# Hybrid decoder step with expert retrieval: the sample's second w_out half in eight alternating transfers, the score blocks in another order, and the second head routed between the first rows

## Chip, cores, metric

The kernel runs on one core of one Trainium2 chip. The metric is the device time of one execution in microseconds (us). In the profile the engines are PE (TensorE), PEld (its weight loads), DVE (VectorE), ACT (ScalarE), POOL (GpSimd) and SP (SyncE, which here only issues transfers). SP's transfers go over queue q1, POOL's over q0; both are carried out by the same 16 DMA engines.

## What is computed

One layer of a decoder for a prompt of 256 tokens and for a sample group of 32 tokens (8 sequences of 4), with shared weights, all in float32. Cut to what matters:

```python
z = x @ w_in                       # HGRN2 heads and NSA heads
x = LN(alpha*x + concat(hgrn(z), nsa(z)) @ w_out)
x = LN(alpha*x + mem_attend(x))    # 4-head cross-attention, 256 memory tokens
q = (x @ peer_w_q).reshape(n, 8, 2, 128)              # PEER: 8 heads, two halves
s = einsum('nhcd,hckd->nhck', q, sub_keys)            # scores against 2 x 128 keys
s1, i1 = top_k(s[:, :, 0], 16); s2, i2 = top_k(s[:, :, 1], 16)
top_s, j = top_k(s1[..., :, None] + s2[..., None, :], 16)   # 16 experts per head
e = 128 * i1[...] + i2[...];  gate = softmax(top_s)
h = gelu(u_tab[e] . x);  y = sum(gate * h * v_tab[e])  # 128 rows of u and v per token
x = LN(alpha*x + y)
```

The last stage fetches 128 rows of 4 KB from peer_u and 128 from peer_v for each of the 288 tokens.

## The kernel before

**Tiles.** The tokens lie in three tiles: prompt tile 0 and 1 (128 tokens each) and tile 2 (the 32 sample tokens). The engines' programs are written out by hand, one function per engine in `layer_kernel`, and meet at semaphores. Results of PE go through eight PSUM banks in a fixed order: each result is a job with a key, such as `("pq", t, q)`. `filled(eng, key)` waits until PE has written it, `evacuated` until it has been copied out.

**Expert stage.** The experts are worked off in NSTEP = 288 steps, 9 groups of PICK = 32: group g holds two heads (32 experts) of one prompt tile, 4 groups per tile; group 8 is the sample's. One step is one expert for 128 tokens: POOL gathers `u` (128 rows, 0.5 MB) with the indices Ei, DVE multiplies it with x and sums (L1327), which gives hidden values `hcur` and frees the slot (`u_free`). There are USLOTS = 6 slots for u and VSLOTS = 10 for v. After a group ACT takes the gelu, DVE forms w4 (k == 1 of the next group), PE transposes it (L1820, at k == 2), DVE spreads it into wz (L1341, at k == 3), and PE multiplies four gathered v rows at a time (L1836, `m = n - PICK - 5`, so first at step 37) and then frees the v slots (`v_done`). The value gather needs turned indices ETi: PE transposes E4 (L1815), DVE casts them into ETi (L1349, in group 0 at step 12). POOL interleaves the value gathers of steps 16 to 25 for the first 10 v slots; from step 42 on one v gather follows each u gather, and one that reuses a slot waits for `v_done`.

**Who moves the steps.** On DVE, ACT and PE the expert stage is a generator (`peer()`), and `stream.upto(n)` runs it to step n. Other work lies between: the list SIDE gives side jobs with a first and last step, STEP is the resulting due step of each job, and `pace(eng, key)` runs the stream to STEP[key] before a job is waited for or begun. A stream therefore stands still while its engine is inside a side job or waits there. POOL's program has its own due steps: cmp_at for the pages of the compressed caches (40, 42, 50 and then 4 steps after their predecessors' jobs), key_at and val_at.

**Routing.** `experts(g, first, count)` is the DVE work that makes indices from scores: two rounds of max, max_index and match_replace per list (`best16`), sums, again best16, and the arithmetic of the index. It is a generator too; each `yield` ends a piece of work, and `peer()` takes some `next(route)` in each step. Group 0 is routed in two halves: head 0 (`experts(0, 0, 1)`) raises e_half, upon which POOL gathers rows 0 and 1; head 1 (`experts(0, 1, 1)`) raises e_ready, which POOL wants at row 16. Both run through before the first row, at L1590 to L1595, and `mem_max(1)` of the cross-attention of tile 1 follows. Then come step 0, `mem_weighted(1)`, and `residual("mw", 1)`, whose jobs have step 13, and `norm`.

**Score blocks.** `quad(t, q)` on PE makes the scores of group 4*t+q in three jobs: pq (x2T times a quarter of peer_w_q), pqT (transposes), ps (times the keys); ACT copies each out before the next. QUADS is their order. The quarters of peer_w_q lie in wbuf 0 (q = 0), 2 (q = 1), 1 (q = 2) and 0 again (q = 3): the transfer of q = 2 (group 19 of W_GROUPS) waits for mw(1,1) to have used wbuf 1, that of q = 3 (group 20) for pq(1,0). x2T of tile 1 is turned after the norm of tile 1.

**Sample's weights.** `by_quarters` on PE reads them from two buffers wside[0] and wside[1], each [128, 4, 1024]; `side_weights(n)` on SP loads them. The second half of w_out needs its rows in another order: partitions 0 to 63 take rows 512 to 767, partitions 64 to 127 rows 768 to 1023, in two transfers of 1 MB (L642 to L644). SP issues them when spv(1) is filled, with the first half in one transfer before and the norm's rows `lnps` behind.

```python
for g in range(2):
    rows = src[512 + 256 * g:768 + 256 * g, :].rearrange("(j d) n -> d j n", d=64)
    sp.dma_start(dst[64 * g:64 * g + 64, :, :], rows).then_inc(done, 16)
```

Of the kernel before, what the change touches and what calls it, by code (L numbers as in the profile page):

```python
# [184 lines left out]
QUADS = [(0, 0), (0, 1), (0, 2), (1, 0), (1, 1), (1, 2), (0, 3), (1, 3)]  # L185
# [9 lines left out]
    ([("att", 2), ("kE", 2)], 90, 91),  # L195
    ([("oin", 2), ("ost", 2)], 93, 94),
    ([("US", b) for b in range(N_SAMPLE)], 95, 99),
    ([("gs", 0), ("gs", 1), ("sc4", 0)], 100, 100),
    (key_jobs(0, 0), 101, 102), (key_jobs(0, 1), 103, 104), ([("oT", 2), ("spcT", 0)], 105, 105),
    (key_jobs(0, 2), 106, 107), ([("imp", 0), ("skT", 0, 0, 2), ("skT", 0, 1, 2)], 108, 109),  # L200
    (key_jobs(0, 3), 110, 111), ([("impj", 0)], 112, 112), ([("skT", 0, 2, 2), ("skT", 0, 3, 2)], 113, 114),
    (score_jobs(0), 115, 116), ([("sc4", 1)], 118, 118),
    ([("spT", 0, k) for k in range(4)], 122, 124), ([("spv", 0)], 128, 128),
    (key_jobs(1, 0), 128, 129), ([("spcT", 1), ("spvT", 0)], 130, 132),
    (key_jobs(1, 1), 132, 133), ([("imp", 1), ("skT", 1, 0, 2), ("skT", 1, 1, 2)], 134, 135),
    (key_jobs(1, 2), 136, 137), (key_jobs(1, 3), 138, 139), ([("impj", 1)], 139, 139),
    ([("skT", 1, 2, 2), ("skT", 1, 3, 2)], 140, 141),
    (score_jobs(1), 142, 143),
    ([("spT", 1, k) for k in range(4)], 149, 151), ([("spv", 1)], 154, 154), ([("spvT", 1)], 157, 157),
    ([("wop", c) for c in range(2)], 160, 160), ([("wo", 2, c) for c in range(2)], 161, 161),  # L210
    ([("x1T", 2, c) for c in range(2)], 166, 166),
    ([("mqp", c) for c in range(2)], 168, 168), ([("mqs", c) for c in range(2)], 169, 169), ([("mqT",)], 170, 170),
    ([("smkT", b, q) for b in range(4) for q in range(4)], 172, 183), ([("sms", 0)], 186, 186),
    ([("smpT", 0)], 190, 190), ([("smo", 0, k) for k in range(2)], 192, 193),
    ([("smkT", 4, q) for q in range(4)], 195, 197), ([("smoT", 0, k) for k in range(2)], 198, 198),
    ([("smkT", b, q) for b in range(5, 8) for q in range(4)], 199, 207), ([("sms", 1)], 210, 210),
    ([("smpT", 1)], 214, 214), ([("smo", 1, k) for k in range(2)], 216, 217), ([("smoT", 1, k) for k in range(2)], 219, 219),
    ([("mwp", c) for c in range(2)], 223, 223), ([("mw", 2, c) for c in range(2)], 224, 224),
    ([("x2T", 2, c) for c in range(2)], 229, 229),
    ([("skeyTs", q) for q in range(4)], 230, 231),  # L220
    ([("pqp", c) for c in range(2)], 231, 231), ([("pqs", c) for c in range(2)], 232, 232),
    ([("pqp", c) for c in range(2, 4)], 234, 234), ([("pqs", c) for c in range(2, 4)], 235, 235), ([("pqTs",), ("pss",)], 237, 238),
# [2363 lines left out]
```

## Time and profile before

| | |
|---|---|
| median of 3 runs | 1323.2 us (1322.02 to 1329.27) |
| profiled execution: its own time | 1328.25 us |
| its span, first to last instruction | 1326.5 us |
| mean granted clock of TensorE | 0.81 |
| busy: PE, PEld, DVE, ACT, POOL | 64%, 33%, 54%, 17%, 50% |
| moved by DMA | 428.5 MB, mean 323 GB/s |
| u gathers (L844) on POOL | 288, 1047 ns each |
| DVE's product with u (L1327) | 288, 1224 ns each |
| matmuls of v (L1836) | 1104, 887 ns each |
| share of POOL's gather queue q0 of 16 engines' span | 62.3% |
| share of SP's queue q1 | 23.6% |

The table is from one profiled execution. "L1327" is line 1327 of the kernel. A stretch of the timeline is read by four numbers: how long each engine was busy, TensorE's granted clock (1.00 is 2.4 GHz, 0.50 is 1.2 GHz), the share of time in which the DMA engines were busy (it can come out slightly over 1), and the GB/s they moved. Idle time of an engine is shown with what ended it; "issue" means that the profile shows no wait for another engine.

### The profile page before, as it was taken

How to read it: one execution, taken by the hardware profiler on the slowest of the kernel's cores; microseconds unless marked ns; L12 is line 12 of the kernel's file. 1: busy time of each engine (PE TensorE's matmuls, PEld its weight loads, DVE VectorE, ACT ScalarE, POOL GpSimd, SP SyncE). 2: the span in 40 equal slices, each digit the busy share in tenths (PEclk: the TensorE clock that was granted, in tenths of full speed). 3: DMA queues.
4: the chain of work that ended last, by engine and by line, in shares of the span. 5: the costliest groups of instructions: out<-in, count | busy, mean ns of one | idle time of the engine just before them, and what ended most of it. 6: DMA issues, size and time to landing. Idle time of an engine off the chain costs nothing.

```text
span 1326.5 us, 12915 instructions
## 1 busy us (share of the span) xinstructions
PE 845.0 (64%) x4547; PEld 436.6 (33%) x4547; DVE 721.3 (54%) x1816; ACT 224.6 (17%) x433; POOL 659.3 (50%) x631
## 2 busy tenths in 40 slices
PE   7999899998857878778544543265444334523344
PEld 5666654545523355455312211022031111100000
DVE  1233673215995944656984783496276253764431
ACT  2211441111302233120111110121121011100000
POOL 4000100000566677666677776457565455577772
PEclk9999899999979989997776767677687677656578
DMA  6874233741699899999999999999999999999995
GB/s 217 215 219 128 72 127 97 284 158 64 204 361 403 310 410 411 408 383 400 347 381 409 409 407 358 372 411 410 415 410 407 404 394 409 358 371 374 391 380 235
DMA packets 145055, 428.52 MB, mean 323 GB/s; under 512 B 26080, under 2 KB 33696, under 8 KB 141664
## 3 DMA queue, kind: packets, MB, share of 16 engines
q0 software_dynamic: 87168, 318.82, 62.3%
q1 hardware_dynamic: 57824, 108.89, 23.6%
q8 instruction: 37, 0.61, 0.2%
q14 instruction: 26, 0.21, 0.0%
HBM read 420.74 MB, written 6.52 MB: 322 GB/s over the span
## 4 chain that ended last, share of the span: by engine, by line
PE 35%; DMA 25%; POOL 23%; issue 9%; DVE 4%; ACT 2%; SPq 0%; POOLq 0%; DVEq 0%; ACTq 0%
PE banks L1896 18%; DMA u<-in_peer_u,Ei 12%; POOL v L844 11%; POOL u L844 11%; DMA v<-in_peer_v,ETi 8%; PE banks L1836 4%; PE banks L1903 2%; DMA wbuf<-in_w_in 2%; DMA ws<-in_peer_w_q 2%; DVE u L1327 1%; DMA wbuf<-in_peer_w_q 1%; POOL slv L844 1%; ACT subg L1101 1%; PE banks L2060 1%; DVE sstate L1627 1%
## 5 line engine op out<-in xcount | busy, mean ns | idle before, releaser
L1327 DVE CUSTOM_DVE_ANT_0 u<-u,xt 128x1024 f32<-128x1024 f32 x288 | 351.8, 1224 | 324.8 <-DMA u<-in_peer_u,Ei 321.3
L844 POOL DMA_INDIRECT u<-in_peer_u,Ei x288 | 301.4, 1047 | 393.0 <-DVE Ei L1304 191.9
L1836 PE MATMUL banks<-v,wz 128*32 128x512 f32 x1104 | 210.7, 887 | 288.8 <-DMA v<-in_peer_v,ETi 253.4
L844 POOL DMA_INDIRECT v<-in_peer_v,ETi x276 | 303.8, 1101 | 109.2 <-issue 85.2
L1836 PEld LDWEIGHTS banks<-v,wz 128*32 128x32 f32 x1104 | 42.2, 141 | 394.6 <-issue 374.0
L859 POOL TENSOR_TENSOR z<-z,par 128x512 f32<-128x512 f32 x2 | 2.5, 1292 | 123.7 <-ACT zs L995 123.7
L2266 PE MATMUL banks<-subT,w1s 128*128 128x252 f32 x256 | 59.2, 388 | 5.9 <-issue 4.5
L1896 PE MATMUL banks<-wbuf,x2T 128*128 128x512 f32 x112 | 51.8, 617 | 14.6 <-DMA wbuf<-in_peer_w_q 11.9
L1896 PE MATMUL banks<-wbuf,memT 128*128 128x512 f32 x128 | 55.9, 593 | 0.0
L2266 PEld LDWEIGHTS banks<-subT,w1s 128*128 128x128 f32 x256 | 48.7, 194 | 18.7 <-issue 11.4
L1896 PE MATMUL banks<-wbuf,xT 128*128 128x512 f32 (+1 forms) x128 | 49.7, 546 | 1.5 <-DMA wbuf<-in_w_in 1.5
L1896 PEld LDWEIGHTS banks<-wbuf,x2T 128*128 128x128 f32 x112 | 21.7, 199 | 42.9 <-issue 42.9
L1896 PEld LDWEIGHTS banks<-wbuf,memT 128*128 128x128 f32 x128 | 24.1, 190 | 28.9 <-issue 28.7
L1896 PEld LDWEIGHTS banks<-wbuf,xT 128*128 128x128 f32 x128 | 24.1, 190 | 25.9 <-issue 22.4
L1903 PE MATMUL banks<-xT,wbuf 128*128 128x288 f32 x128 | 31.6, 408 | 0.0
L1896 PE MATMUL banks<-wbuf,mixT 128*128 128x512 f32 x64 | 27.9, 594 | 1.6 <-issue 1.6
L1896 PE MATMUL banks<-wbuf,mixTm 128*128 128x512 f32 x64 | 27.9, 594 | 1.4 <-issue 1.4
L1896 PE MATMUL banks<-wbuf,x1T 128*128 128x512 f32 x64 | 28.0, 592 | 0.0
L2254 PE MATMUL banks<-cst,subg 128*128 128x128 f32 x128 | 18.3, 298 | 14.4 <-ACT subg L1101 14.4
L504 ACT ACTIVATE KTm<-banks 128x512 f32<-128x512 f32 x32 | 16.8, 602 | 61.0 <-PE banks L2474 61.0
L1903 PEld LDWEIGHTS banks<-xT,wbuf 128*128 128x128 f32 x128 | 24.2, 190 | 8.2 <-issue 1.7
L941 ACT ACTIVATE gcur<-hcur 128x32 f32<-128x32 f32 x9 | 2.1, 229 | 137.5 <-DVE hcur L1327 137.4
(459 smaller groups left out, 1260.6 us busy)
## 6 DMA issues: line engine op xcount, KB each, us to landing
wbuf<-in_w_in SPq DMA_DIRECT2D x4, 2048.0 KB, 15.8
wbuf<-in_peer_w_q SPq DMA_DIRECT2D x4, 2048.0 KB, 10.2
mck<-in_cache_mem_k SPq DMA_DIRECT2D x8, 1024.0 KB, 17.7
mcv<-in_cache_mem_v SPq DMA_DIRECT2D x8, 1024.0 KB, 13.0
ws<-in_peer_w_q SPq DMA_DIRECT2D x4, 2048.0 KB, 19.9
u<-in_peer_u,Ei POOLq DMA_INDIRECT x288, 9.9
v<-in_peer_v,ETi POOLq DMA_INDIRECT x276, 10.0
wbuf<-in_w_mem_k SPq DMA_DIRECT2D x2, 2048.0 KB, 8.4
```

Of the source, the lines that this page charges most:

```text
L504: ins = nc.scalar.activation(dst, src, ACT.Copy, scale=1.0 if scale is None else scale)
L844: return nc.gpsimd.indirect_dma_start(out=dst, out_offset=None, in_=table, in_offset=bass.IndirectOffsetOnAxis(ap=index, axis=0)).then_inc ...
L859: nc.gpsimd.tensor_tensor(gate, gate, bc(hng[0:n], 1, H), ALU.mult).then_inc(s_gz, 1)
L1101: nc.scalar.copy(subg[:, :, :, :], sub[f % 3][:, :].rearrange("p (s g d) -> p g s d", s=16, g=2)).then_inc(s_sorted, 1)
L1327: v.tensor_tensor_reduce(out=uslot[n % USLOTS][:, :], in0=uslot[n % USLOTS][:, :], in1=xt[:, g // 4, :], scale=1.0, scalar=0.0, op0=ALU.mu ...
L1627: ins = v.scalar_tensor_tensor(out=sstate[:, b, h, :], in0=sstate[:, b, h, :], scalar=dec[:, h, NCH + b:NCH + b + 1], in1=bank(key)[:, P * ...
L1836: ins = mm(psum[32 * j:32 * j + 32, c, :], wz[:, o % 2, i, j, :], vbuf(m + j)[:, GW * c:GW * c + GW], start=first, stop=last)
L1896: ins = mm(o[0:n, 0:w], xs[:, k, t0:t0 + n], wt[:, k, 0:w], start=(k == 0), stop=(k == KC - 1))
L1903: ins = mm(o[:, 0:n], wt[:, k, cols:cols + P], xs[:, k, 0:n], start=(k == 0), stop=(k == KC - 1))
L2060: ins = mm(o[:, K * i:K * i + K], qn[r, h % 4, t0:t0 + P], kn[r, br, 0:K], start=True, stop=True)
L2254: ins = tr(o[:, P * m:P * m + P], rows[:, D * g:D * g + D].rearrange("p (k c) -> p c k", c=8)[:, c, :], ident)
L2266: ins = mm(split(o[:, 0:4 * NCB], NCB), w1s[:, n, :], part, start=(n == 0), stop=(n == 15))
```

## The change

1. `side_weights` loads the second half of the sample's w_out in eight transfers of 256 KB (64 partitions, 4 KB each) that alternate between partitions 0 to 63 and 64 to 127; S_DMAS follows.
2. The order of the score blocks becomes (0,0), (0,1), (1,0), (1,1), (0,2), (1,2), (0,3), (1,3): those of tile 1's first two quarters come ahead of tile 0's third. x2T of tile 1 moves from step 18 to 17 and now precedes all of them. All side jobs behind come 4 steps earlier, with POOL's fetches (cmp_at) and DVE's `affine(1)`.
3. Of the first group, only head 0 is routed before the first row. Head 1 is routed inside the steps: 9 pieces before row 0, 5 before each of rows 1 to 4. Steps 0 to 2 come before `mem_max(1)`, step 3 before `mem_weighted(1)`. PE's transpose of E4 for group 0 moves from step 1 to 12, DVE's cast to ETi from step 12 to 14, the start of group 1's routing from step 4 to 6.
4. The sample's routing (group 8) starts in step 13 of group 7 with 5 pieces a step and ends in step 22 (before: 17, 6, 24).

```diff
-QUADS = [(0, 0), (0, 1), (0, 2), (1, 0), (1, 1), (1, 2), (0, 3), (1, 3)]
+QUADS = [(0, 0), (0, 1), (1, 0), (1, 1), (0, 2), (1, 2), (0, 3), (1, 3)]
 SIDE = [
...
     ([("mw", 1, c) for c in range(2)], 13, 13),
-    (quad_jobs(0, 2), 15, 15), ([("x2T", 1, c) for c in range(2)], 18, 18),
-    (quad_jobs(1, 0), 22, 23), (quad_jobs(1, 1), 28, 29), (quad_jobs(1, 2), 34, 34),
-    (quad_jobs(0, 3), 38, 38), (quad_jobs(1, 3), 42, 43),
-    *cmp_jobs(46),
+    ([("x2T", 1, c) for c in range(2)], 17, 17),
+    (quad_jobs(1, 0), 19, 20), (quad_jobs(1, 1), 23, 24), (quad_jobs(0, 2), 27, 28), (quad_jobs(1, 2), 33, 33),
+    (quad_jobs(0, 3), 36, 36), (quad_jobs(1, 3), 39, 40),
+    *cmp_jobs(42),
...
-S_DMAS = [2 if key == ("w_out", 0, 1) else 1 for key in S_GROUPS]
+S_DMAS = [8 if key == ("w_out", 0, 1) else 1 for key in S_GROUPS]
...
-                for g in range(2):
-                    rows = src[512 + 256 * g:768 + 256 * g, :].rearrange("(j d) n -> d j n", d=64)
-                    sp.dma_start(dst[64 * g:64 * g + 64, :, :], rows).then_inc(done, 16)
+                for j in range(4):
+                    for g in range(2):
+                        row = 512 + 256 * g + 64 * j
+                        sp.dma_start(dst[64 * g:64 * g + 64, j, :], src[row:row + 64, :]).then_inc(done, 16)
...
-        cmp_at = [40, 42, 50] + [STEP["subT", (f - 3) // 4, (f - 3) % 4, 0] + 4 for f in range(3, 8)]
+        cmp_at = [36, 38, 46] + [STEP["subT", (f - 3) // 4, (f - 3) % 4, 0] + 4 for f in range(3, 8)]
...
         root(4, s_lnv, s_lnr, small[:, 170:190], P)
-        copy_quad(act, 0, 2, 2)
         copy_turned(act, "x2T", x2T[1], [1])
-        for n, (t, q) in enumerate(QUADS[3:]):
-            copy_quad(act, t, q, n + 3)
+        for n, (t, q) in enumerate(QUADS[2:]):
+            copy_quad(act, t, q, n + 2)
...
                 g, k = n // PICK, n % PICK
+                if n == 0:
+                    route = experts(0, 1, 1)
+                if n < 5:
+                    for _ in range(5 if n else 9):
+                        next(route, None)
+                if n == 5:
+                    for _ in route:
+                        pass
...
-                if k == (10 if g else 12) and g < NGRP:
+                if k == (10 if g else 14) and g < NGRP:
...
-                    start, last, each = (17, 24, 6) if g == NGRP - 2 else (4, 20, 3)
+                    start, last, each = (13, 22, 5) if g == NGRP - 2 else (4 if g else 6, 20, 3)
...
         for r in range(2):
             copy_first(dve, r)
-            for _ in experts(0, r, 1):
-                pass
+        for _ in experts(0, 0, 1):
+            pass
+        stream.upto(3)
         mem_max(1)
...
-        stream.upto(1)
+        stream.upto(4)
         mem_weighted(1)
         residual("mw", 1)
         norm(1, small[:, 170:190], s_lnv, s_lnr, 4, None, None, s_ln)
-        stream.upto(44)
+        stream.upto(40)
         affine(1)
...
-                if k == (8 if g else 1) and g < NGRP:
+                if k == (8 if g else 12) and g < NGRP:
...
         by_tile("mw", "w_mem_o", 1)
-        quad(0, 2, 2)
         pace(pe, ("x2T", 1, 0))
         turn("x2T", xt, [1], s_ln)
-        for n, (t, q) in enumerate(QUADS[3:]):
-            quad(t, q, n + 3)
+        for n, (t, q) in enumerate(QUADS[2:]):
+            quad(t, q, n + 2)
```

The remaining lines of SIDE, from the compressed keys to the sample's scores, are the same jobs with both steps lowered by 4.

## Rows read from the trace of the kernel before

**Rows 1.** The page, part 2: busy tenths in 40 slices of the span

```profile
DMA  6874233741699899999999999999999999999995
GB/s 217 215 219 128 72 127 97 284 158 64 204 361 403 310 410 411 408 383 400 347 381 409 409 407 358 372 411 410 415 410 407 404 394 409 358 371 374 391 380 235
```

**Rows 2.** Length; PE, PEld, DVE, ACT, POOL busy; granted clock, DMA share, GB/s

```profile
335.00:375.00 40.00, 32.30 (x126) 18.82 (x125) 37.73 (x116) 10.50 (x22) 23.27 (x18) 0.99 0.73 234
375.00:430.00 55.00, 37.16 (x115) 18.26 (x116) 36.97 (x76) 12.48 (x24) 38.58 (x35) 0.88 1.03 405
430.00:460.00 30.00, 25.57 (x113) 10.97 (x112) 27.08 (x80) 5.05 (x8) 20.46 (x17) 0.94 0.86 298
815.00:840.00 25.00, 10.41 (x49) 2.05 (x50) 4.85 (x14) 0.60 (x1) 10.00 (x11) 0.57 1.04 292
1135.00:1250.00 115.00, 40.32 (x231) 9.30 (x233) 68.51 (x158) 4.22 (x6) 87.86 (x81) 0.59 0.98 368
```

**Rows 3.** POOL in order of time: start, length, instruction, idle before and releaser

```profile
333.85 1.06 POOL L844 DMA_INDIRECT u<-in_peer_u,Ei  x1 [191.89 <-DVE Ei L1304]
...
366.88 1.34 POOL L844 DMA_INDIRECT u<-in_peer_u,Ei  x1 [0.30 <-issue]
372.71 0.94 POOL L844 DMA_INDIRECT v<-in_peer_v,ETi  x1 [4.50 <-issue]
...
435.91 1.90 POOL L844 DMA_INDIRECT v<-in_peer_v,ETi  x1 [1.41 <-PE banks L1836]
```

**Rows 4.** The gather of row 0 alone: from issue to landing

```profile
DMA to landing us min/median/max: 4.3/4.3/4.3
```

**Rows 5.** DVE in order of time, same columns

```profile
332.90 0.48 DVE L1261 MAX8 tv<-sc 128x8 f32<-128x128 f32 x2
...
343.14 1.41 DVE L1566 TENSOR_REDUCE small<-banks 128x2 f32<-128x512 f32 x2
...
344.79 1.23 DVE L1327 CUSTOM_DVE_ANT_0 u<-u,xt 128x1024 f32<-128x1024 f32 x1
...
369.72 0.84 DVE L1349 CAST ETi<-banks 32x32 int32<-32x32 f32 x4
...
371.97 1.41 DVE L1226 SCALAR_TENSOR_TENSOR xt<-xt,banks 128x512 f32<-128x512 f32 x2
...
430.93 1.23 DVE L1341 TENSOR_TENSOR wz<-banks,cst 128x1024 f32<-128x1024 f32 x1 [5.54 <-PE banks L1820]
```

**Rows 6.** POOL's gathers grouped, 335 to 375 us: busy, mean ns, idle before

```profile
L844 POOL DMA_INDIRECT u<-in_peer_u,Ei x17 | 22.3, 1313 | 12.2 <-DVE hcur L1327 7.6 <-issue 4.6
```

**Rows 7.** PE in order of time

```profile
383.89 9.20 PE L1896 MATMUL banks<-wbuf,x2T 128*128 128x512 f32 x16 [11.95 <-DMA wbuf<-in_peer_w_q]
...
396.30 1.04 PE L1889 MATMUL banks<-cst,xt 128*128 128x128 f32 x8
399.99 7.10 PE L1896 MATMUL banks<-wbuf,x2T 128*128 128x512 f32 x16 [2.65 <-issue]
...
410.25 7.03 PE L1896 MATMUL banks<-wbuf,x2T 128*128 128x512 f32 x16
```

**Rows 8.** ACT in order of time

```profile
348.40 0.60 ACT L504 ACTIVATE pqst<-banks 128x512 f32<-128x512 f32 x1 [1.56 <-PE banks L1896]
```

**Rows 9.** A stretch of 5 us in which the halves of w_out arrive

```profile
820.00:825.00 5.00, 3.31 (x20) 0.60 (x16) 1.59 (x4) 0.00 (x0) 2.82 (x3) 0.50 1.03 257
```

**Rows 10.** The prompt's w_out: stretches of 2 us

```profile
106.00:108.00 2.00, 2.00 (x22) 1.88 (x21) 1.40 (x3) 0.00 (x0) 0.00 (x0) 1.00 1.05 407
110.00:112.00 2.00, 2.00 (x6) 0.95 (x5) 1.93 (x9) 0.00 (x0) 0.00 (x0) 1.00 1.06 212
```

**Rows 11.** A stretch of 5 us in which the sample's states are updated

```profile
635.00:640.00 5.00, 2.45 (x18) 1.83 (x17) 4.96 (x15) 0.20 (x1) 4.11 (x3) 0.50 0.86 258
```

**Rows 12.** Stretches of 5 us around PE's idle time

```profile
370.00:375.00 5.00, 1.95 (x5) 0.57 (x3) 4.70 (x15) 0.00 (x0) 1.88 (x2) 0.95 0.63 189
380.00:385.00 5.00, 1.11 (x2) 0.62 (x3) 4.83 (x15) 0.00 (x0) 3.84 (x3) 0.50 1.03 406
```

More of the change, by code:

```diff
@@ L190 @@
     ([("mw", 1, c) for c in range(2)], 13, 13),
-    (quad_jobs(0, 2), 15, 15), ([("x2T", 1, c) for c in range(2)], 18, 18),
-    (quad_jobs(1, 0), 22, 23), (quad_jobs(1, 1), 28, 29), (quad_jobs(1, 2), 34, 34),
-    (quad_jobs(0, 3), 38, 38), (quad_jobs(1, 3), 42, 43),
-    *cmp_jobs(46),
[L195 to L222, printed above, removed]
+    ([("x2T", 1, c) for c in range(2)], 17, 17),
+    (quad_jobs(1, 0), 19, 20), (quad_jobs(1, 1), 23, 24), (quad_jobs(0, 2), 27, 28), (quad_jobs(1, 2), 33, 33),
@@ new lines @@
+    (quad_jobs(0, 3), 36, 36), (quad_jobs(1, 3), 39, 40),
+    *cmp_jobs(42),
+    ([("att", 2), ("kE", 2)], 86, 87),
+    ([("oin", 2), ("ost", 2)], 89, 90),
+    ([("US", b) for b in range(N_SAMPLE)], 91, 95),
+    ([("gs", 0), ("gs", 1), ("sc4", 0)], 96, 96),
+    (key_jobs(0, 0), 97, 98), (key_jobs(0, 1), 99, 100), ([("oT", 2), ("spcT", 0)], 101, 101),
+    (key_jobs(0, 2), 102, 103), ([("imp", 0), ("skT", 0, 0, 2), ("skT", 0, 1, 2)], 104, 105),
+    (key_jobs(0, 3), 106, 107), ([("impj", 0)], 108, 108), ([("skT", 0, 2, 2), ("skT", 0, 3, 2)], 109, 110),
@@ new lines @@
+    (score_jobs(0), 111, 112), ([("sc4", 1)], 114, 114),
+    ([("spT", 0, k) for k in range(4)], 118, 120), ([("spv", 0)], 124, 124),
+    (key_jobs(1, 0), 124, 125), ([("spcT", 1), ("spvT", 0)], 126, 128),
+    (key_jobs(1, 1), 128, 129), ([("imp", 1), ("skT", 1, 0, 2), ("skT", 1, 1, 2)], 130, 131),
+    (key_jobs(1, 2), 132, 133), (key_jobs(1, 3), 134, 135), ([("impj", 1)], 135, 135),
+    ([("skT", 1, 2, 2), ("skT", 1, 3, 2)], 136, 137),
+    (score_jobs(1), 138, 139),
+    ([("spT", 1, k) for k in range(4)], 145, 147), ([("spv", 1)], 150, 150), ([("spvT", 1)], 153, 153),
@@ new lines @@
+    ([("wop", c) for c in range(2)], 156, 156), ([("wo", 2, c) for c in range(2)], 157, 157),
+    ([("x1T", 2, c) for c in range(2)], 162, 162),
+    ([("mqp", c) for c in range(2)], 164, 164), ([("mqs", c) for c in range(2)], 165, 165), ([("mqT",)], 166, 166),
+    ([("smkT", b, q) for b in range(4) for q in range(4)], 168, 179), ([("sms", 0)], 182, 182),
+    ([("smpT", 0)], 186, 186), ([("smo", 0, k) for k in range(2)], 188, 189),
+    ([("smkT", 4, q) for q in range(4)], 191, 193), ([("smoT", 0, k) for k in range(2)], 194, 194),
@@ new lines @@
+    ([("smkT", b, q) for b in range(5, 8) for q in range(4)], 195, 203), ([("sms", 1)], 206, 206),
+    ([("smpT", 1)], 210, 210), ([("smo", 1, k) for k in range(2)], 212, 213), ([("smoT", 1, k) for k in range(2)], 215, 215),
+    ([("mwp", c) for c in range(2)], 219, 219), ([("mw", 2, c) for c in range(2)], 220, 220),
+    ([("x2T", 2, c) for c in range(2)], 225, 225),
+    ([("skeyTs", q) for q in range(4)], 226, 227),
+    ([("pqp", c) for c in range(2)], 227, 227), ([("pqs", c) for c in range(2)], 228, 228),
@@ L223 @@
+    ([("pqp", c) for c in range(2, 4)], 230, 230), ([("pqs", c) for c in range(2, 4)], 231, 231), ([("pqTs",), ("pss",)], 233, 234),
     ([("yfold", c) for c in range(2)], NSTEP + 40, NSTEP + 40),
```

## The prediction

> **What bounds the kernel now.** I read the page's 40 slices first [rows 1]. From about a quarter of the span on, the DMA engines are 90% busy or more in nearly every slice, and they move about 410 GB/s. That is the expert stage: 288 gathers of peer_u and 288 of peer_v, 0.5 MB each, with the sample's weights and caches among them. Where a stage is bound by transfers, removing a wait of PE, DVE or POOL is worth only the DMA time that it had left empty. So I next read stretches by their GB/s [rows 2], and count as loss of a stretch its length times (1 - GB/s / 410). From 335 to 375 us, 234 GB/s: 17.2 us lost. From 375 to 430, 405: under 1. From 430 to 460, 298: 8.2. From 815 to 840, 292: 7.2, at a DMA share of 1.04, so the engines are busy and yet slow. From 1135 to 1250, 368 at 0.98: 11.8. The change works on the first four of these, and moves the side work of the rest.
>
> All my times are in the profiled execution: span 1326.5, its own time 1328.25. The median shown is 1323.2, 0.996 of it. A measurement of this kernel can tell about 0.5% (6.6 us) from no change.
>
> **Part 1, the second head between the first rows.** The first half of the indices is ready at 333.0; POOL gathers row 0 at 333.85 and it lands 4.3 us later, at 338.2 [rows 3, 4]. DVE meanwhile routes the second head, 332.9 to 343.2, 10.3 us in 25 steps of the generator (0.41 each), takes the maxima, and reaches row 0 at 344.8 [rows 5]. After the change row 0 comes behind 9 of these steps, at 336.6, but must wait for its landing: DVE idles 1.6, ends row 0 at 339.4, row 1 (5 steps and 1.15 us) at 342.6, row 2 at 345.8, the maxima at 347.4 (before 344.8), row 3 at 350.6. The gathers of rows 6 to 9 leave some 5 us sooner. It does not last: rows 3 to 12 hold the same DVE work, and POOL is slow there, since 17 u gathers take 1.31 us each plus 0.30 [rows 6], against 0.94 in quiet. In the trace a gather is long just where DVE runs the routing's short operations. The Trainium skill ("SBUF — State Buffer", Who interferes with whom) says that DVE's two-port modes shut GpSimd out while it writes descriptors; by that rule moving the routing only moves the slow gathers. I take gather 16 where it was, at 366 to 367: zero for this half.
>
> The price stands behind it. The first value gather needs the turned indices, which DVE casts at step 12, at 369.7, ahead of the residual of tile 1 at 372.0 [rows 5]. It left at 372.7, behind the end of mw(1,1) [rows 3, 7]. Now the cast is at step 14, and mw has step 13, so DVE does residual and norm first, then rows 13 and 14. The maxima, 2.6 us late, hold up ACT's exps and with them its copy of the queries of block (0,1), at 348.4 before: by 1.0 (ACT idled 1.56 ahead of it [rows 8]) to 2.6, and I take 1.5. PE's mw then ends at 373.5 and not 372.0. The first half of the residual is done by then; its other half (0.7) and the norm (3.3, as 371.97 to 376.7 less 1.4) end at 377.5, and two rows (2.3), three routing steps (1.2) and the cast (0.84) give 381.9. **The first value gather is 9.2 us late**, and POOL's u gathers stand behind it. What DMA has in that time: the tail of the u gathers (to about 371.5) and 2 MB of peer_w_q, issued at 373.5 (5.1 us at 410). Before, 370 to 383.5 held 4.4 MB (5 us at 189 GB/s, 8.5 at 406 and more [rows 12]); now it holds 0.6 of tail, 2.1 of weights and 0.1 of values, 2.8. Loss: 1.6 MB, **+4.0 us**. Ends: 0 (if POOL's early gathers refill it) and +9.2.
>
> **Part 2, the order of the score blocks.** Before, PE stood idle from 372 to 383.9 for the weights of the third block [rows 7]. The new order goes from the norm straight to x2T of tile 1 (3.7 us from the transposes at 396.3 to the next block at 400.0) and block (1,0), at 381.2, whose weights are there. Four blocks at 10.2 us (410.25 to 420.43) and 2.2 us for one block at the lower level of TensorE's clock (9.20 against 7.03: after the idle time before 383.9 the granted clock was 0.50, 1.2 of 2.4 GHz [rows 12]) end at 424.2. Here lies the one wait on PE: DVE stood from 425.3 to 430.9 for wz, waiting for PE's transpose L1820 [rows 5], since PE was inside block (1,2). Behind that wait POOL ran out of free slots, the first value matmuls came late, value gather 10 left at 435.9, and DMA ran dry [rows 2, 3].
>
> Now the steps. DMA is full again from 383.1 and works off 10 value and 26 u gathers, two pages (2 units each) and 2 MB of peer_w_q (4): 44 units at 1.29 us, until 440. DVE was at row 35 by 425.4 (430.93 less its wait); by part 1 it comes there 4 us later, with w4 turned by PE at 425.7, in front of block (0,3). The wz ends by 430.6 at the latest and not at 432.2, and the 5.5 us wait is gone. Late next is value gather 10: its slot needs PE's step 37, which comes only behind block (0,3), at 436.2, and some 2.3 us of matmuls: 438.5 (before 435.9). That is just ahead of the end of DMA's backlog at 440, so it is covered, and the cover is thin. Left of the 8.2 us are some 3, POOL filling its slots again beside the routing of group 2. **-5.2 us**; ends: 0 and -8.2. The blocks end some 9 us sooner, so the w1s load is sooner too, beside full DMA queues: 0.
>
> **Part 3, w_out in eight transfers.** 2 MB go to 128 partitions (one transfer), 2 MB to halves. While the halves run, DMA moves 257 GB/s in a stretch of its full share [rows 9]. Does alternating pieces let both halves run at once? The nearest rows are the prompt's own w_out: 1 MB to all partitions at 407 GB/s, then lower half, upper half, 512 KB each, at 212 [rows 10]: back to back, nothing shared. The new pieces are 256 KB, in rows of 4 KB, and lie beside gathers, which let engines drift apart. The ends are 0 and -7.2; I take **-1.5**, near the row, since a shorter piece hides a larger part behind such a drift. Six more issues keep SP busy a little longer; the norm rows behind them are wanted only after PE's matmuls on these weights: 0. The Trainium skill forbids even this gain: "DMA: Bandwidth & Descriptors", Rules for kernel authors, says of two transfers to the two partition halves: don't bother, they serialize. By it part 3 is 0 and the sum 1.5 higher. The trace agrees at 512 KB; no row shows 256.
>
> **Part 4, everything 4 steps earlier.** Each side job keeps its distance to the fetches, which move too (POOL's pages at 36, 38, 46; DVE's affine at 40). What shifts is where groups of 32 begin. The eight states (258 GB/s, DVE busy in 4.96 of 5 us [rows 11]) now end before the group's w4 and wz, 1.5 us of DVE: **-0.5**, ends +2 and -2, since the scores of the sample fall into the routing instead. The last group's routing comes at steps 13 to 22, from 17 to 24, 5 a step; POOL did not wait for its indices before: 0. Four rows more run in the last stage, where POOL limits: 8 gathers, each (1/368 - 1/410) of 0.5 MB, 0.15 us: +1.2, less 0.7 for the lighter steps: **+0.5**. Semaphores and constants: 0.
>
> **Sum:** +4.0 - 5.2 - 1.5 - 0.5 + 0.5 = -2.7, so 1325.6 for the profiled execution, times 0.9962: 1320.5.
>
> **Rivals.**
> A. Forecast: the head gains and loses about the same, the weights gain little. 1320.5, own range 1316 to 1326. Chance 0.50.
> B. The halves overlap in full: gathers interleave packet by packet, so 4-packet pieces never stay in step. -7.2 for -1.5: sum -8.4, 1314.8. For: DMA is busy at 1.04, so what is missing is balance, not work. Against: 212 at 512 KB. 0.20.
> C. The head gains more: the late value gather is covered (+1, the weights and the early u gathers fill DMA), and the 430 to 460 hole closes wholly (-8.2). Sum -8.7, 1314.6. For: in the hole every engine waits on one transpose. Against: POOL's slow gathers, which no order removes. 0.16.
> D. Slower: value gather 10 decides. If PE ends block (0,3) after DMA's backlog ends (beyond 440), for instance by the lower clock or a wait within the blocks, the hole stays at 8.2 and starts 2.6 us later, on top of part 1: +4.0 + 2.6 + 0.5 = +7.1, 1330.3. For: only 1.5 us of cover. Against: backlog is counted without the landing time of its last gathers. 0.09.
> E. The change doesn't do what it says in part 1: DVE waits for landings, nothing is gained or lost in slots, the value gather is no later in effect and parts 2 and 3 give 1 each. Within 2 us of before: 1321 to 1323. 0.05.
>
> **Numbers.** B and C lie more than 6.6 us below 1323.2: 0.36 faster. A and E: 0.55 the same. D: 0.09 slower. The range takes in A, B, C and E with what their terms leave open, and leaves out the low end of B and C together (-12 and below) and most of D: 1312.5 to 1328.5.
>
> **What would show it.** Right: first v gather of POOL near 382 and not 373, with DMA under 300 GB/s between 370 and 384; DVE's wait for L1820 at step 35 gone, 430 to 460 above 350 GB/s; the stretch of the halves still near 290 GB/s. Wrong in part 3 if that stretch shows 380 or more; wrong in part 1 if DMA stays full through 370 to 384, or if gather 16 leaves before 362; wrong in part 2 if POOL idles over 6 us before value gather 10. More than 4 us from stretches that I put at 0 (375 to 430, 460 to 600, 875 to 1125) would make the working wrong even where the time fits.

## The result, and the profile after

The changed kernel is slower. Its median is 1335.75 us (20 runs, 1325.3 to 1341.7) against 1326.53 us for the kernel before (20 runs): ratio 1.0069, 95% interval 1.005 to 1.0088, some 9.2 us. I had forecast 1320.5, in 1312.5 to 1328.5, and gave the slower side 9 in 100; against a kernel before of 1323.2 us, as I knew it, +9.2 would have been outside too. The profiled execution took 1335.18 us, its span 1333.4 (before 1328.25 and 1326.5): 6.9 us more in the pair of traces that is read here.

First the stretches of the changed kernel (columns as in [rows 2]: busy times, granted clock, DMA share, GB/s).

```profile
335.00:375.00 40.00, 34.52 (x123) 21.86 (x122) 31.54 (x94) 10.06 (x21) 19.02 (x16) 0.87 0.65 221
375.00:430.00 55.00, 39.25 (x112) 18.69 (x110) 36.61 (x83) 11.27 (x21) 30.64 (x29) 0.89 0.88 331
430.00:460.00 30.00, 24.40 (x90) 12.52 (x94) 22.41 (x58) 5.33 (x10) 19.58 (x17) 0.86 0.86 318
...
600.00:700.00 100.00, 57.98 (x368) 32.99 (x368) 77.64 (x221) 16.26 (x29) 74.98 (x65) 0.66 1.02 393
...
815.00:840.00 25.00, 6.62 (x32) 1.42 (x33) 4.50 (x7) 0.60 (x1) 7.72 (x9) 0.54 1.04 290
840.00:1000.00 160.00, 79.43 (x506) 34.95 (x505) 99.09 (x298) 31.39 (x58) 98.66 (x91) 0.71 1.01 402
...
1125.00:1250.00 125.00, 47.34 (x263) 11.03 (x263) 73.69 (x169) 6.58 (x10) 91.29 (x85) 0.65 1.00 382
```

By length times (1 - GB/s / 410), as in the prediction: 335 to 375 loses 18.4 us (17.2 before), **375 to 430 10.6 (0.7 before)**, 430 to 460 6.7 (8.2), 815 to 840 7.3 (7.2). The stretch that had been full is now the worst, and the three that the change was to mend are within 1.5 us of what they were. Two stretches moved by more than the prediction's terms for them; here are their rows in the kernel before, with that of 1125 to 1250:

```profile
600.00:700.00 100.00, 56.70 (x372) 32.44 (x370) 77.75 (x225) 14.01 (x28) 69.37 (x62) 0.72 1.00 376
...
840.00:1000.00 160.00, 80.59 (x490) 34.45 (x485) 104.72 (x317) 29.26 (x57) 99.98 (x93) 0.72 1.03 411
...
1125.00:1250.00 125.00, 46.73 (x258) 11.07 (x262) 72.49 (x164) 6.59 (x10) 88.79 (x82) 0.60 0.98 372
```

600 to 700 gained 4.1 us (376 to 393 GB/s), 840 to 1000 gave 3.5 back (411 to 402). The stretch from 1125 to 1250 lost 3.0 us less (372 to 382 GB/s), but all work lies some 7 us later there, so a fixed stretch does not hold the same work. So look at 375 to 430 in steps of 5 us, with the clock ahead of it:

```profile
350.00:355.00 5.00, 4.22 (x20) 3.80 (x18) 4.90 (x12) 1.66 (x3) 3.16 (x2) 0.50 0.33 90
355.00:360.00 5.00, 4.27 (x21) 3.94 (x20) 4.97 (x18) 0.85 (x3) 4.08 (x4) 0.52 0.75 231
...
370.00:375.00 5.00, 5.00 (x13) 2.19 (x12) 0.21 (x1) 0.00 (x0) 0.00 (x0) 1.00 0.00 0
375.00:380.00 5.00, 1.35 (x4) 0.28 (x2) 3.00 (x7) 0.20 (x1) 0.00 (x0) 1.00 0.36 125
380.00:385.00 5.00, 2.40 (x9) 2.03 (x10) 4.77 (x14) 2.90 (x8) 0.01 (x1) 0.53 0.78 296
385.00:390.00 5.00, 5.00 (x7) 1.88 (x7) 4.90 (x15) 0.00 (x0) 4.08 (x4) 0.50 0.50 139
390.00:395.00 5.00, 4.62 (x11) 1.67 (x9) 3.47 (x11) 0.35 (x1) 3.78 (x5) 0.95 0.93 346
```

Between 370 and 375 nothing is transferred at all, and DMA is full again only at 395. In [rows 12] it moved 189 from 370 to 375 and was full from 375 on. And PE ran at a granted clock of 0.50 from 350 to 360, the lower of its two levels (1.2 GHz), where it had been 1.00. POOL, in order of time (columns as in [rows 3]):

```profile
332.70 1.06 POOL L845 DMA_INDIRECT u<-in_peer_u,Ei  x1 [192.23 <-DVE Ei L1304]
...
364.71 0.93 POOL L845 DMA_INDIRECT u<-in_peer_u,Ei  x1 [0.30 <-issue]
384.99 0.94 POOL L845 DMA_INDIRECT v<-in_peer_v,ETi  x1 [19.36 <-DVE ETi L1357]
...
449.45 1.32 POOL L845 DMA_INDIRECT v<-in_peer_v,ETi  x1 [5.72 <-PE banks L1845]
```

The u gathers stop at 364.7, about where I left them. The first value gather is at 385.0, not 372.7 [rows 3] and not at my 381.9; counted from the first u gather it comes 52.3 us later, in the kernel before 38.9. Value gather 10 is at 449.5, not 438.5. DVE shows what the first one waited for:

```profile
345.27 1.41 DVE L1574 TENSOR_REDUCE small<-banks 128x2 f32<-128x512 f32 x2
...
369.52 0.69 DVE L1226 SCALAR_TENSOR_TENSOR xt<-xt,banks 128x512 f32<-128x512 f32 x1 [0.46 <-PE banks L1905]
376.46 0.69 DVE L1226 SCALAR_TENSOR_TENSOR xt<-xt,banks 128x512 f32<-128x512 f32 x1 [6.25 <-PE banks L1905]
...
379.50 0.81 DVE L1240 TENSOR_SCALAR xt<-xt,small 128x1024 f32<-128x1024 f32 x1
...
383.89 0.84 DVE L1357 CAST ETi<-banks 32x32 int32<-32x32 f32 x4
...
435.86 1.22 DVE L1349 TENSOR_TENSOR wz<-banks,cst 128x1024 f32<-128x1024 f32 x1
```

The two halves of the residual lie 6.25 us of waiting apart, then comes the norm, then two rows, then the cast into ETi, 14.2 us after it was in [rows 5]. On PE and ACT one sees why mw itself, and with it the second half of the residual, was late, and why value gather 10 was:

```profile
349.73 1.09 PE L2211 MATMUL banks<-cst,pqst 128*128 128x128 f32 x4 [2.57 <-ACT pqst L504]
...
356.09 5.57 PE L2186 MATMUL banks<-PTmp,mvt 128*128 128x128 f32 x32 [0.73 <-issue]
...
362.38 13.97 PE L1905 MATMUL banks<-wbuf,mixTm 128*128 128x512 f32 x32 [0.61 <-issue]
...
431.70 1.08 PE L2211 MATMUL banks<-cst,pqst 128*128 128x128 f32 x4 [6.53 <-ACT pqst L504]
...
435.41 0.42 PE L1829 MATMUL banks<-cst,w 128*128 128x128 f32 x1
...
447.23 1.92 PE L1845 MATMUL banks<-v,wz 128*32 128x512 f32 x16
```

```profile
348.99 0.60 ACT L504 ACTIVATE pqst<-banks 128x512 f32<-128x512 f32 x1
...
430.84 0.23 ACT L942 ACTIVATE gcur<-hcur 128x32 f32<-128x32 f32 x1 [10.60 <-DVE hcur L1335]
430.98 0.58 ACT L504 ACTIVATE pqst<-banks 128x512 f32<-128x512 f32 x1
```

mw (the row at 362.38; the row before it is mem_values, 5.57 us for work that took 3.81 in the kernel before) ends at 376.4 instead of 371.9. Later, ACT stood 10.60 us before the gelu of group 0, and its copy of block (1,2), which PE had done at 425.2, was queued behind: PE idled 6.53 us, ended block (0,3) at 447, and only then made the first value matmul (447.23).

### The profile page after: what moved, and what is told of

The parts are those of the page before. It is cut to its first block, busy times and chain, and to the rows that moved or that the text cites. A ratio compares the mean times of both kernels' runs of the same rounds, so it can differ in the third digit from the quotient of the medians.

```text
span 1333.4 us, 12923 instructions
## 1 busy us (share of the span) xinstructions
PE 852.4 (64%) x4547; PEld 446.3 (33%) x4547; DVE 722.4 (54%) x1816; ACT 228.5 (17%) x435; POOL 653.1 (49%) x631
## 4 chain that ended last, share of the span: by engine, by line
PE 34%; DMA 27%; POOL 22%; issue 8%; DVE 6%; ACT 2%; SPq 1%; POOLq 0%; DVEq 0%; ACTq 0%
PE banks L1905 15%; DMA u<-in_peer_u,Ei 11%; POOL v L845 11%; POOL u L845 10%; DMA v<-in_peer_v,ETi 9%; PE banks L1845 4%; PE banks L1912 2%; PE banks L2274 2%; DMA ws<-in_w_out 2%; DMA wbuf<-in_w_in 2%; DMA ws<-in_peer_w_q 2%; DVE u L1335 2%; DMA w2s<-in_cmp_v_w 1%; PE banks L1880 1%; PE banks L2186 1%
## 5 line engine op out<-in xcount | busy, mean ns | idle before, releaser
L845 POOL DMA_INDIRECT v<-in_peer_v,ETi x276 | 296.3, 1074 | 132.8 <-issue 80.1
L1226 DVE SCALAR_TENSOR_TENSOR xt<-xt,banks 128x512 f32<-128x512 f32 (+1 forms) x12 | 8.2, 683 | 39.3 <-PE banks L1905 37.6
```

Of the source, the lines that this page charges most:

```text
L845: return nc.gpsimd.indirect_dma_start(out=dst, out_offset=None, in_=table, in_offset=bass.IndirectOffsetOnAxis(ap=index, axis=0)).then_inc ...
L1226: release(dve, v.scalar_tensor_tensor(out=x, in0=x, scalar=ALPHA, in1=bank((name, t, c))[0:n], op0=ALU.mult, op1=ALU.add), (name, t, c), w ...
```

## The experiments

All ratios are to the kernel before on the same chip: medians of 7 to 12 runs of the one and 27 to 35 of the other. Each kernel has one profiled execution, and it need not be a typical one: those of p24_order_only (1334.11 us, its median 1321.71) and a_cast12 (1336.36, median 1326.09) were the slowest of their twelve. "Distance" is the time from POOL's first u gather to its first value gather; it is counted so because the first u gather itself lies anywhere from 329.8 to 334.9 us in the profiled executions.

**The change taken apart.** Three kernels each make one part of the change in the kernel before: p3_weights_only, p1_head_only (routing between rows, maxima after row 2, turn and cast at steps 12 and 14, group 1's routing from step 6), and p24_order_only (QUADS, SIDE, cmp_at, affine, the last group's routing). Their edits are those parts of the diff shown above, unaltered.

> The kernel before with the second half of w_out in eight alternating transfers and nothing else. Theory (alternating pieces still run one after the other): ratio to the kernel before 1.000, within 0.2%, and 815 to 840 us at about 290 GB/s as before (292). Rival (the pieces overlap and the loss went elsewhere in the changed kernel): 5 to 7 us less, ratio 0.995, that stretch at 380 GB/s or more.

Measured: 1324.33 against 1324.78 us, ratio 1.0020 (0.9994 to 1.0045). 815 to 840 us:

```profile
815.00:840.00 25.00, 9.01 (x38) 1.89 (x42) 5.39 (x12) 2.24 (x3) 8.37 (x10) 0.52 1.04 299
```

299 GB/s against 292, and 290 in the whole change. No gain, and the rival is excluded. In the changed kernel SP's eight issues take 5.0 us, and the pieces land in 22.6 us (median), while DMA moves 246 to 279 GB/s at full share (stretches of 2 us, 818 to 838). Alternating 256 KB pieces do not let the halves overlap; the Trainium skill's rule ("DMA: Bandwidth & Descriptors", Rules for kernel authors: they serialize) held at this size too.

> The kernel before with the second head routed between the first rows, the turn and the cast of the indices at steps 12 and 14, and nothing of the new block order. Theory (the late first value gather costs DMA time): first value gather at about 385 (372.7 before), ratio 1.003 to 1.007, that is +4 to +9 us. Rival 1 (the later gather is covered by the backlog that the earlier u gathers make): within 2 us, ratio 1.000 to 1.001. Rival 2 (only together with the new block order does it cost, since PE's blocks then end later): within 2 us here, and the loss shows in neither part alone.

Measured: 1335.3 against 1324.78, ratio 1.0077 (1.0045 to 1.0108), distance 48.3 (383.14 less 334.85). **The head part alone makes the whole loss.** Both rivals fall. My figure for the size was exceeded a little.

> The kernel before with the new order of the score blocks and every side job 4 steps earlier, the head and the weights left alone. Theory (block (0,3) at step 36 stands ahead of the first value matmuls at step 37, and value gather 10 waits for them): value gather 10 later than 436 although PE has the wz early; my figure is 440 to 444, ratio 1.000 to 1.004. Rival (with the early first value gather PE reaches the blocks in time and the order does what it was costed at): value gather 10 at or before 433, 5 us less than before, ratio 0.996.

Measured: 1321.71 against 1324.78, ratio 0.9979 (0.9957 to 1.0001), distance 38.9 as before. The order, with the side jobs' new steps (parts 2 and 4 together), is worth some 2.8 us, if anything. Of the two expectations neither holds whole. The time lies between them (1.000 and 0.996), and so does value gather 10, at 435.6, since PE turned w4 at once and then still did a block ahead of the first value matmuls:

```profile
422.97 0.27 PE L1819 MATMUL banks<-cst,w 128*128 128x128 f32 x1
423.08 7.03 PE L1895 MATMUL banks<-wbuf,x2T 128*128 128x512 f32 x16
430.89 0.63 PE L2201 MATMUL banks<-cst,pqst 128*128 128x128 f32 x4 [0.78 <-ACT pqst L504]
432.29 1.13 PE L2206 MATMUL banks<-skT,pqT 128*128 128x128 f32 x8 [0.78 <-ACT pqT L504]
433.35 1.92 PE L1835 MATMUL banks<-v,wz 128*32 128x512 f32 x16
```

ACT waits for the gelu's row here too (4.95 us), but the row is there by the time PE has finished block (1,2), so that PE loses nothing; in the changed kernel it came 5.7 us later than that. 600 to 700 us moves 392 GB/s in this kernel and 369 in the head part alone, so the 4 us gained there come from the order or from the side jobs that moved with it. That 700 to 815 moves 394 here (before 409) is no loss given back: the halves of w_out arrive earlier in this kernel, and the slow stretch that lay at 815 to 840 (292 GB/s in the kernel before) lies mostly ahead of 820, with 815 to 840 at 362.

```profile
805.00:820.00 15.00, 3.64 (x16) 0.68 (x16) 2.46 (x4) 0.00 (x0) 3.99 (x5) 0.50 1.03 253
```

**Block (0,3) behind the first value matmuls.**

```diff
-    (quad_jobs(0, 3), 36, 36), (quad_jobs(1, 3), 39, 40),
+    (quad_jobs(0, 3), 38, 38), (quad_jobs(1, 3), 40, 41),
```

> The changed kernel with block (0,3) at step 38 and (1,3) at 40 to 41 in place of 36 and 39 to 40, so that the first value matmuls (step 37) stand ahead of block (0,3) on PE. Theory (this place in PE's order makes value gather 10 late): value gather 10 at 439 to 442 in place of 449.5, 430 to 460 above 350 GB/s (318), 3 to 6 us less than the changed kernel, ratio to the kernel before 1.002 to 1.005. Rival (ACT's wait for the gelu ahead of its copy of block (1,2), or a wait for landings, sets it): value gather 10 stays within 2 us of 449.5 and the time within 2 us of the changed kernel, ratio 1.006 to 1.008.

Measured in the changed kernel: 1330.66 against 1324.78, ratio 1.0059 (1.0034 to 1.0085); value gather 10 at 442.9, distance to it from the first u gather 110.3 us in place of 116.8; 430 to 460 at 361 GB/s in place of 318. The mechanism is there (442.9 just outside my 439 to 442), the gain in time is not: 0.1% less than the changed kernel's 1.0069, within the uncertainty, where I expected 3 to 6 us.

> The kernel before with the new block order and the side jobs 4 steps earlier (ratio 0.998 when run with the blocks (0,3) and (1,3) at 36 and 39), now with block (0,3) at step 38 and (1,3) at 40 to 41. Head and weights as before. Theory (block (0,3) stands ahead of the first value matmuls on PE and holds value gather 10, 435.6 there): value gather 10 at 427 to 430, 430 to 460 at 380 GB/s or more (354 there), 2 to 4 us less than with block (0,3) at 36: ratio 0.994 to 0.997. Rival (the transfers' backlog covers it, and 430 to 460 is short because of POOL's long gathers beside DVE's routing): value gather 10 earlier, but the time within 1 us, ratio 0.997 to 0.999.

Measured in the order alone: 1322.87 against 1326.00, ratio 0.9969 (0.9945 to 0.9992), against 0.9979 with the block at 36. Value gather 10 at 434.1, not at 427 to 430: with the block out of the way PE waits for DVE's wz, and the first value matmuls take 3.64 us, not 1.92.

```profile
423.43 0.27 PE L1819 MATMUL banks<-cst,w 128*128 128x128 f32 x1
426.81 3.64 PE L1835 MATMUL banks<-v,wz 128*32 128x512 f32 x16 [3.10 <-DVE wz L1340]
```

430 to 460 is at 326 GB/s, lower than the 354 with the block at 36. So the theory failed in this kernel on both of its signs, and a gain over step 36 is not shown. Its ratio is the lowest of this study and its interval lies below 1, but it overlaps those of p24_order_only and a_mended.

**The place of the cast.** The same one line, in the changed kernel back to 12 and in the kernel before on to 14:

```diff
# in the changed kernel (a_cast12)
-                if k == (10 if g else 14) and g < NGRP:
+                if k == (10 if g else 12) and g < NGRP:
# in the kernel before (b_cast14)
-                if k == (10 if g else 12) and g < NGRP:
+                if k == (10 if g else 14) and g < NGRP:
```

> The changed kernel with that cast back at step 12. Theory (the cast's place): first value gather behind the end of mw at 376 to 377 (385.0 in the changed kernel), 4 to 8 us less than the changed kernel, ratio to the kernel before 0.999 to 1.003. Rival (late maxima and mw): ratio 1.005 to 1.008 as the changed kernel.

> The kernel before with the cast of the turned indices at step 14 in place of 12, and nothing else. It lays the cast behind the residual and the norm of tile 1. Theory (the cast's place alone makes the late value gather and the loss): first value gather at 380 to 382 (372.7 before), about 370 to 383 us short of transfers, ratio 1.003 to 1.007. Rival (the loss of the routing between the rows comes from the routing itself, by late maxima and a late mw): this run within 0.15% of the kernel before.

Measured, a_cast12: 1326.09 against 1326.00, ratio 0.9993 (0.9969 to 1.0017). **This line alone takes the loss away**, 0.76% with intervals apart. DVE casts ahead of the residual again, and the first value gather (distance 44.3) has no wait for it; mw's last matmul ended at 378.0, 0.8 us ahead:

```profile
334.50 1.06 POOL L845 DMA_INDIRECT u<-in_peer_u,Ei  x1 [191.89 <-DVE Ei L1304]
...
378.76 0.94 POOL L845 DMA_INDIRECT v<-in_peer_v,ETi  x1 [11.44 <-issue]
```

Measured, b_cast14: 1328.91 against 1326.00, ratio 1.0023 (1.0000 to 1.0047), distance 46.8, 375 to 430 at 346 GB/s. The gather is late (378.6, expected 380 to 382) and a loss appears, just at the lower edge of certainty, but it is a third of what the head part costs at a distance only 1.5 us greater.

**Both repairs together.**

> The changed kernel with the cast at step 12 and block (0,3) at step 38, (1,3) at 40 to 41. If the two causes add (cast 4 to 8 us, block (0,3) 1 to 5 us): ratio to the kernel before 0.995 to 1.000. If they hide each other: no better than the better of the two single repairs, 1.001 or more.

Measured: 1326.03 against 1326.00, ratio 1.0006 (0.9985 to 1.0028), distance 44.2. No better than the cast alone (0.9993); a second loss from block (0,3) that adds to the cast's does not show.

**The clock.** The maxima of the memory scores one row sooner, so that ACT's exps, and its copy for PE behind them, are sooner:

```diff
-        stream.upto(3)
+        stream.upto(2)
         mem_max(1)
```

> The changed kernel with the cast at step 12, and with the maxima of the memory scores after row 1 in place of row 2. The distance from the first u gather to the first value gather was 38.9 us in the kernel before, 52.3 in the changed one, 44.3 in the changed one with the cast at 12, where PE still ran at a granted clock of 0.5 to 0.6 from 350 to 360. Theory (PE's idle time of 2.57 us, waiting for ACT behind the late maxima, lowered the clock and made mw later): the clock stays at 1.0 there, the distance is 39 to 41, 1 to 3 us less than with the cast alone, ratio to the kernel before 0.996 to 0.999. Rival (the clock falls whatever the maxima do, or mw is late for another reason): distance 43 to 45, ratio 0.999 to 1.001.

Measured (with the cast at 12): PE's wait for the copy is 0.84 us, its clock 1.00, the distance 40.3.

```profile
346.62 0.63 PE L2211 MATMUL banks<-cst,pqst 128*128 128x128 f32 x4 [0.84 <-ACT pqst L504]
348.03 1.13 PE L2216 MATMUL banks<-skT,pqT 128*128 128x128 f32 x8 [0.78 <-ACT pqT L504]
```

```profile
350.00:355.00 5.00, 3.71 (x31) 3.51 (x32) 4.93 (x14) 1.65 (x3) 3.55 (x3) 1.00 0.42 117
355.00:360.00 5.00, 4.39 (x20) 2.50 (x19) 4.93 (x17) 2.10 (x4) 4.08 (x4) 1.00 0.89 293
```

The theory on the distance holds: 4 us of the lateness came from here, the wait and the clock together. The head part alone, whose clock did not fall in its profile, agrees: 48.3 against the changed kernel's 52.3. But the time is 1323.11 against 1323.86, ratio 1.0000 (0.9972 to 1.0029), where I expected 0.996 to 0.999: 4 us of lateness less bring no gain over the cast alone that shows, though the two intervals would hide one of 1 to 3 us and its profile lost 4.3 us less transfer time (table below).

**More u gathers ahead of the first value gather** (V_EARLY = 18 in place of 16, in the changed kernel).

> The changed kernel with the first value gather behind u gather 18 in place of 16 in POOL's program, and nothing else. Theory (the loss is DMA time without work, since POOL's u gathers stand behind the value gather): gathers 17 and 18 run from 366 to 370, 370 to 375 moves 150 GB/s or more (0 in the changed kernel), 2 to 3 us less than the changed kernel, ratio 1.004 to 1.005. Rival (the first value gather's time itself counts, not the work in the hole, as the value side has to catch up): within 1 us of the changed kernel, ratio 1.006 to 1.008.

Measured: 1334.89 against 1323.86, ratio 1.0069 (1.0041 to 1.0098): no gain, though the two gathers ran and the loads came into the hole. The hole did not vanish, it moved:

```profile
365.00:370.00 5.00, 5.00 (x13) 2.13 (x13) 2.26 (x9) 0.00 (x0) 0.94 (x1) 1.00 0.88 307
370.00:375.00 5.00, 3.99 (x10) 1.49 (x8) 0.87 (x2) 0.00 (x0) 0.00 (x0) 1.00 0.01 4
375.00:380.00 5.00, 1.96 (x8) 1.56 (x8) 4.43 (x11) 1.00 (x4) 0.00 (x0) 0.80 0.98 331
380.00:385.00 5.00, 2.79 (x4) 1.28 (x5) 4.80 (x18) 2.10 (x7) 2.06 (x2) 0.50 0.40 115
```

365 to 370 went from 229 to 307 GB/s, and then come 4, 331 (the load of peer_w_q) and 115. The distance stayed at 52.2. My figure of 150 GB/s from 370 to 375 was a miss. Over the 125 us from the first u gather the profile lost 35.1 us against the changed kernel's 37.5 (the measure of the table below), which the time does not show.

> The new block order with block (0,3) at step 38 (ratio 0.997 on its own) and the first value gather behind u gather 18. Head and weights as before. Before, 370 to 375 us moved 189 GB/s. Theory: that stretch rises to 350 or more, 1.5 to 2.5 us less, ratio 0.994 to 0.996. Rival (value gathers late by two places cost what the hole gives): ratio 0.996 to 0.999.

Measured: 1323.47 against 1323.86, ratio 0.9976 (0.9946 to 1.0006). From 370 to 375 it moved 317 GB/s (expected 350 or more). No gain over 0.9969 without it.

> The whole change with four repairs: cast at step 12, maxima after row 1, block (0,3) at step 38, first value gather behind u gather 18. If the routing of the second head between the rows is worth something once its costs are gone, this is faster than the new order without it (the run beside it): ratio 0.991 to 0.994. If it gives nothing (POOL's gathers are as long beside the routing wherever it stands): the same as that run within 0.15%, ratio 0.994 to 0.997.

Measured: 1322.31 against 1323.86, ratio 0.9980 (0.9960 to 1.0000), distance 40.2. The whole change with four repairs is faster than as made, by 0.9%, and within 0.05% of the run beside it, which has no routing between the rows. That routing gives nothing that shows once its costs are gone.

**How the cost grows with lateness.** The cast in the kernel before at steps 15 and 16 (no routing between rows), and the head part alone with the cast at 12:

> The kernel before with the cast of the indices at step 15, nothing else. At step 14 the first value gather came 46.8 us behind the first u gather (38.9 before) and the time rose by 0.23%. Theory 1 (the cost is small while other transfers cover it, and one for one beyond some 8 us): distance 48 to 50, ratio 1.004 to 1.006. Theory 2 (lateness costs little at any size, the routing between the rows costs the rest): ratio 1.002 to 1.003.

> The kernel before with the cast of the indices at step 16, nothing else. Theory 1: distance 50 to 53, as in the changed kernel (52.3), ratio 1.007 to 1.009. Theory 2: ratio 1.002 to 1.004.

> The head part alone (second head routed between the first rows, old block order, old weights), with the cast at step 12. Theory 1 (only the late value gather costs): distance 39 to 42, since the clock did not fall in the head part alone, ratio 0.999 to 1.002. Theory 2 (the routing between the rows costs of itself): ratio 1.004 or more at the same distance.

Measured, with the kernels above that have the cast or the maxima moved or one part alone, first those with the old order, then those with the new. "us" is the ratio's excess times 1326.5. "Lost" is the prediction's measure in the profiled execution, 125 us times (1 - GB/s / 410), over the 125 us from the first u gather, so that the same work is compared; its rounding is 0.2 us.

| kernel | routing between rows | order new | distance, us | ratio, interval | us | lost |
|---|---|---|---|---|---|---|
| before | no | no | 38.9 | 1 | 0 | 27.1 |
| p1_cast12 | yes | no | 43.1 | 1.0018 (0.9986 to 1.0050) | +2.4 | 30.5 |
| b_cast14 | no | no | 46.8 | 1.0023 (1.0000 to 1.0047) | +3.1 | 29.3 |
| p1_head_only | yes | no | 48.3 | 1.0077 (1.0045 to 1.0108) | +10.2 | 32.6 |
| b_cast15 | no | no | 49.1 | 1.0027 (0.9999 to 1.0055) | +3.6 | 32.0 |
| b_cast16 | no | no | 51.8 | 1.0052 (1.0021 to 1.0083) | +6.9 | 33.8 |
| p24_order_only | no | yes | 38.9 | 0.9979 (0.9957 to 1.0001) | -2.8 | 25.3 |
| a_cast12_max2 | yes | yes | 40.3 | 1.0000 (0.9972 to 1.0029) | 0 | 26.2 |
| a_cast12 | yes | yes | 44.3 | 0.9993 (0.9969 to 1.0017) | -0.9 | 30.5 |
| changed kernel | yes | yes | 52.3 | 1.0069 (1.0050 to 1.0088) | +9.2 | 37.5 |

The last of the series in the kernel before, with the changed kernel's hole and none of its routing:

```profile
331.53 1.06 POOL L844 DMA_INDIRECT u<-in_peer_u,Ei  x1 [191.94 <-DVE Ei L1304]
...
383.37 1.00 POOL L844 DMA_INDIRECT v<-in_peer_v,ETi  x1 [19.07 <-DVE ETi L1349]
```

Theory 1 had the direction right and the size too high (1.0052 for 1.007 to 1.009, 1.0027 for 1.004 to 1.006); theory 2's 1.002 to 1.003 holds at 15, its 1.002 to 1.004 at 16 does not. Lateness of the cast costs by itself, 6.9 us for 13.0 (1.0021 to 1.0083), and the transfers lost tell the same: 2.2, 4.9 and 6.7 us more than before, for 3.1, 3.6 and 6.9 measured. p1_cast12 decides nothing: its distance (43.1, expected 39 to 42) came out longer (here the clock did fall, to 0.64), and 1.0018 fits theory 1 but is too uncertain to exclude 2 us of the routing's own. **Open:** p1_head_only lies 6.6 us above b_cast15 at a shorter distance, and in these 125 us its profile lost only 0.6 us more. Their intervals overlap (1.0045 to 1.0055), so this may be chance, or something behind this stretch (over the next 250 us the one lost 12.8 us and the other 10.4); no run tells these apart.

Over those next 250 us the same measure parts the kernels by the side jobs' steps: 9.1 to 12.8 us lost in the seven kernels with the old steps (the kernel before 10.4), 6.7 to 7.3 in eight of the ten with the new ones, the changed kernel among them (7.3), and 9.1 and 9.8 in the other two.

## Why the prediction was wrong, point by point

**Bound now.** Right: DMA's empty stretches rule, and the time went where they grew.

**Part 1 is the step that failed: its term of +4.0 us.** Alone it measured +10.2 (6.0 to 14.3). That the cast behind residual and norm makes the first value gather late and DMA idle was right. "The first value gather is 9.2 us late" was 12.3 by the clock of the trace, 13.4 counted from the first u gather. Two things were missed.
- "The maxima, 2.6 us late, hold up [...] its copy [...] I take 1.5": ACT's copy at 348.99 was 0.6 late by the trace's clock and 1.7 counted from the first u gather. But PE's wait for it grew from 0.84 to 2.57 us, the clock fell to 0.50, and the work behind it took longer: mw ended at 376.4, not 373.5. With the wait back at 0.84 the clock stayed up and the distance fell by 4 us (a_cast12_max2).
- "Loss: 1.6 MB, +4.0 us" counted only 370 to 383.5, and of the 2.8 MB that I put there 2.0 came (150 GB/s): the tail of the u gathers was over before 370, and the load of peer_w_q was issued at 376.4, not at 373.5. From 365 to 395 the changed kernel moved 1135 of a possible 2460 (sums of the six stretches' GB/s: 229, 0, 125, 296, 139, 346), the kernel before 2137 (316, 189, 408, 406, 410, 408). That is 1002 GB/s less over stretches of 5 us, 5.0 MB, 12.2 us at 410. My stretch ended where the first value gather was to leave; the one behind it was partly empty too (139 and 346 GB/s in the 10 us after the gather): POOL had only now begun to issue again.

The cast's place is measured at 10 us in the changed kernel, and in the kernel before at 3.1 us for 7.9 us of lateness and 3.6 for 10.2. By these two, +4.0 was a fair price for the 9.2 us that I forecast. By the head part alone it was not: that was 9.4 us late, as I had forecast, and cost 10.2, with 4.0 outside its interval. So the greater lateness (13.4) explains the changed kernel's size only in part, and where the rest of the head's cost comes from stays open. My upper end for the head, +9.2, lies inside what it measured alone (6.0 to 14.3); the value I took lies below.

**Part 2 failed in its chain, not in its sign.** I had -5.2 for it and 0 for part 4; the two together measured -2.8, with an interval that reaches 0. Of p24_order_only's lost transfers only 1.8 us less fall into the 125 us where part 2 works. In the changed kernel the wait for PE's transpose L1820 went (DVE's wz at 435.86 has no idle time before it), as forecast. What I had late next, block (0,3) ahead of the first value matmuls, was right; when, was not: 447.2 in place of 436.2. I had DVE at row 35 by 429.4; it finished row 31 only at 430.8, ACT's gelu waited for it (422.54 in the kernel before), and in ACT's program the copy of block (1,2) stands behind that gelu. I had followed PE and DVE through step 32 and left ACT out.

**Part 3 failed.** -1.5 was taken against the rule and the nearest row (212 GB/s, [rows 10]); measured alone 2.7 us slower, from 0.8 faster to 6.0 slower. The row (halves back to back) held, and so did the Trainium skill's rule that they serialize ("DMA: Bandwidth & Descriptors", Rules for kernel authors), and "drift" was a guess.

**Part 4.** 600 to 700 gained 4 us and 840 to 1000 lost 3.5, where I had -0.5 and 0. The states' stretch gained more than I gave it: the kernels with the new steps lose some 3 us less between about 460 and 710 us. By the last test of the prediction (no stretch costed at 0 may move by over 4 us) 375 to 430, at 9.9, failed it; 460 to 600 (1.0) and 875 to 1125 (3.0) did not.

**The rivals.** D, value gather 10 decides (+7.1), came nearest in the number, and its hole of 430 to 460 indeed stayed near 7 us. It was not the cause: with block (0,3) out of the way the time fell 0.1%, with the cast back 0.76%. Its sum also left out part 3's -1.5 and part 4's -0.5; with them it is +5.1, 1328.3 us, just inside my range. The case that came true, part 1 at its upper end and little gained back, was in none of them. B (halves overlap) and C (the late gather is covered) had 0.36 together, B against the one row that bore on it.

## What to carry to other kernels

When an instruction is put behind another on an in-order engine, price the whole stretch until the queues behind it are full again, not until it issues; here that was 30 us and not 13. Follow each engine's program, the ones that "only copy" too, through the same step: one gelu in ACT's order held up PE, which held up POOL. And measure the parts of a change singly: here the order was a small gain, the weights nothing, and one constant in the head ate more than both.
